# Where the conditioning matmuls of layer 0 stand among the steps of attention

**Profile.** One profiled execution on the slowest core, in us unless ns is written; L12 is line 12 of the kernel. 1 busy time (PEld: TensorE's weight loads), 2 busy tenths in 40 slices (PEclk: granted clock), 3 DMA queues, 4 the chain that ended last, 5 costly groups with the idle time before them and its releaser, 6 DMA issues.

```text
span 2704.4 us, 41883 instructions; the slowest of 8 cores (2690.0 to 2704.4 us)
## 1 busy us (share of the span) xinstructions
PE 2466.1 (91%) x14955; PEld 1081.2 (40%) x15184; DVE 1150.4 (43%) x1552; ACT 1036.4 (38%) x1571; POOL 299.1 (11%) x323
## 2 busy tenths in 40 slices
PE   2888889999999978999999888899999997799998
PEld 1322224444444433444443222344444453344443
DVE  2344445323325665323244445453232656732333
ACT  4455555302224356302254555551031435630224
POOL 1122210000000030000002222000000002100000
PEclk8999979999999988999999999899999997899999
DMA  9754534555534202555448434155553331122322
GB/s 210 157 74 69 69 54 67 93 95 94 94 63 89 59 1 40 103 103 99 78 73 152 56 55 55 20 89 100 97 94 63 61 60 29 32 47 48 59 51 94
DMA packets 136506, 205.99 MB, mean 76 GB/s; under 512 B 73136, under 2 KB 83376, under 8 KB 135536
## 3 DMA queue, kind: packets, MB, share of 16 engines
q0 software_dynamic: 107824, 158.16, 38.0%
q1 hardware_dynamic: 28480, 45.14, 5.1%
HBM read 322.89 MB, written 31.46 MB: 131 GB/s over the span
## 4 chain that ended last, share of the span: by engine, by line
PE 77%; DVE 6%; issue 6%; ACT 5%; DMA 5%; SPq 0%; DVEq 0%; POOL 0%; ACTq 0%; POOLq 0%
PE pp L654 23%; PE ps L654 19%; PE pp L677 6%; PE ps L884 5%; PE pp L1271 3%; PE pp L1003 3%; PE ps L1028 3%; PE ps L677 2%; PE ps L1271 2%; PE pp L1398 2%; PE pp L1237 2%; DVE scr L976 2%; PE ps L582 2%; PE ps L1037 1%; ACT scr L1021 1%
## 5 line engine op out<-in xcount | busy, mean ns | idle before, releaser
L723 DVE TENSOR_TENSOR big<-big 128x512 bf16<-128x512 f32 x384 | 265.7, 692 | 414.5 <-ACT big L721 414.5
L654 PE MATMUL ps<-hTs,ring 128*128 128x512 bf16 x1488 | 338.4, 382 | 13.8 <-ACT hTs L632 8.8
L654 PE MATMUL pp<-hTs,ring 128*128 128x512 bf16 x1520 | 342.9, 380 | 1.9
L654 PE MATMUL pp<-big,ring 128*128 128x512 bf16 x1362 | 304.9, 379 | 2.7 <-ACT big L721 1.2
L419 POOL DMA_DIRECT2D ring<-wall x140 | 99.0, 707 | 1772.1 <-PE ps L654 512.1
L721 ACT ACTIVATE big<-ps 128x512 f32<-128x512 f32 x190 | 113.2, 596 | 471.9 <-PE ps L654 465.1
L575 ACT ACTIVATE scr<-xTs 128x512 bf16<-128x512 f32 x216 | 133.5, 627 | 336.0 <-DVE xTs L693 276.9
L693 DVE SCALAR_TENSOR_TENSOR xTs<-pp,mod,xTs 128x512 f32<-128x512 f32 x156 | 116.7, 750 | 330.6 <-PE pp L654 239.2
L976 DVE TENSOR_TENSOR scr<-pp,scr 128x768 f32<-128x768 f32 (+2 forms) x192 | 174.7, 911 | 141.9 <-PE pp L1009 70.1
L721 ACT ACTIVATE big<-pp 128x512 f32<-128x512 f32 x194 | 115.4, 596 | 296.1 <-PE pp L654 293.1
L884 PE MATMUL ps<-hTs,ring 128*128 128x512 bf16 x666 | 196.7, 390 | 31.3 <-DVE big L902 9.5
(11 more groups left out here) (117 smaller groups left out, 2704.1 us busy)
## 6 DMA issues: line engine op xcount, KB each, us to landing
ring<-wall POOLq DMA_DIRECT2D x140, 1024.0 KB, 10.8
vo<-big SPq DMA_DIRECT2D x48, 256.0 KB, 6.2
kTo<-big SPq DMA_DIRECT2D x48, 256.0 KB, 2.1
scr<-rpbp POOLq DMA_DIRECT2D x64, 128.0 KB, 3.5
scr<-big SPq DMA_DIRECT2D x128, 54.0 KB, 3.8
xTs<-xT SPq DMA_DIRECT2D x3, 2048.0 KB, 18.7
yT<-scr SPq DMA_DIRECT2D x24, 256.0 KB, 2.1
big<-ckT POOLq DMA_DIRECT2D x2, 512.0 KB, 8.9
```

The source lines that it names most:

```text
L654: ins = e.matmul(ps[pi][:, :], lhsT=w[:, kc, fc * fw:(fc + 1) * fw], rhs=src[:, kc, t * 512:(t + 1) * 512], start=(kc == 0), stop=(kc == n ...
L723: P.op("dve", lambda e: e.tensor_tensor(out=hid[:, hc, t * 512:(t + 1) * 512], in0=ta[:, :], in1=ta[:, :], op=ALU.mult), reads=[ta_r], wri ...
```

**Old kernel.**

- median of three runs: 2704.92 us (2704.63 to 2833.44)
- the profiled execution: 2705.91 us, span 2704.4 us
- TensorE matmul busy: 91% of the span
- VectorE, ScalarE, GpSimd busy: 43%, 38%, 11%
- attention of layer 0, pairs 0 to 7: about 125 to 407 us
- of that 160 to 196 us (pair 1): TensorE busy, granted clock: 31.38 of 36.00 us, 0.95
- 370 to 407 us (pair 7, no fills): the same: 31.03 of 37.00 us, 0.55
- loads into the ring: 140 of 1 MB, median 10.8 us from issue to landing

**Reference program.**

```python
def adaln(cond, w, b):
    m = jax.nn.silu(cond) @ w + b          # w is (1024, 6144) per layer
    return jnp.split(m, 6, axis=-1)

for l in range(DEPTH):
    sh1, sc1, g1, sh2, sc2, g2 = adaln(c, w_ada[l], b_ada[l])    # and the same of c_ctx
    h = modulate(rms_norm(x, norm_g[l, 0]), sh1, sc1)
    # attention: q, k, v = h @ w_qkv; softmax(q k^T / 8 + bias) v per head (16 heads of 64); @ w_o
    # latent tokens see an 8-row window of neighbours and 256 cached keys; prompt tokens their own 256
    x = x + g1 * mixer(h)
    h = modulate(rms_norm(x, norm_g[l, 1]), sh2, sc2)
    x = x + g2 * (jnp.square(jax.nn.relu(h @ w_up[l])) @ w_down[l])
```

**Patch.** Three things. The ring's piece for queries and keys is taken when its first part is issued, not when the fills are listed. Each fill carries a mark whether it ends a group, and a step issues no more fills after a marked one. The conditioning pieces of layer 0 leave the ends of the pairs and the end of attention; two each head the fills of pairs 1, 3 and 5, each marked.

The order of use of the ring in the attention of layer 0 changes with that. Before: qk0, ada4, qk1, ada5, qk2, ada6, qk3, ada7, ada8, ada9, o0, o1. After: qk0, ada4, ada5, qk1, ada6, ada7, qk2, ada8, ada9, qk3, o0, o1.

```diff
             def part(k0, k1):
+                if hp // 2 not in qk_slot:
+                    qk_slot[hp // 2] = use_piece("qk", l, hp // 2)
+                s = qk_slot[hp // 2]
...
-            return [lambda k0=k0: part(k0, k0 + 2) for k0 in range(0, 8, 2)]
+            return [(lambda k0=k0: part(k0, k0 + 2), k0 == 6) for k0 in range(0, 8, 2)]
...
             fills = []
+            if ada_q and hp in (1, 3, 5):
+                fills += [(adaln_piece, True)] * 2
             if hp < 7:
...
                     while fills and (nf - len(fills) + 0.5) * nst <= q * nf:
-                        fills.pop(0)()
+                        fn, last = fills.pop(0)
+                        fn()
+                        if last:
+                            break
...
             while fills:
-                fills.pop(0)()
+                fills.pop(0)[0]()
             if hp % 2 == 0 and hp < 7:
                 done_piece()
-            if ada_q and hp % 2 == 0 and hp < 7:
-                adaln_piece()
         for fn in settle(0):
             fn()
-        if ada_q:
-            adaln_piece()
-            adaln_piece()
```

More of the change, by code:

```diff
@@ L872, in qk_group @@
         def qk_group(hp, which, t, pro):
-            if hp // 2 not in qk_slot:
-                qk_slot[hp // 2] = use_piece("qk", l, hp // 2)
-            s = qk_slot[hp // 2]
             fc = 2 * (hp % 2) + which
```

**Estimate beforehand.** TensorE was taken to set the pace in layer 0 attention. The terms: 2705 + 18 (stalls) - 6 (gain) - 1 (bias loads) = 2716 us; predicted 2715 us, range 2700 to 2728.

**Effect.** New time over old: 1.0028, so close to no change.

The changed kernel took 2716.81 us (median of 20 runs) beside 2708.55 us for the kernel before on the same chips: 1.0028 times, 95% interval 1.0015 to 1.0041. That is 8 us slower, where 2715 us, or 10 us slower, had been forecast. The profiled execution took 2714.63 us; its slowest core is core 6, span 2713.1 us.

What follows compares the result with a forecast made beforehand.

Steps and rivals of the forecast that it cites:

- three stalls of 6 us: Layer 0 attention, pairs 1, 3 and 5: step 3 waits for the late query/key load, some 6 us each, 18 us.
- The gain: Layer 0 attention: 14 us removed less 8 us for pieces inside the steps, 6 us; quicker bias loads 1 us more.
- 14 us taken away at the ends of the pairs and of attention: Layer 0: four pair ends of 2.4 us, 9.6 us, and 4.4 us behind pair 7 before the output projection.
- 8 us paid for the six pieces among the steps: Layer 0 attention steps: six conditioning pieces still cost 0.95 us each, with short waits some 8 us in all.
- quicker bias loads: Quicker bias loads were to give 1 us back.
- the gap of 4 us that was forecast: Behind pair 7 of layer 0: two pieces hold the output projection from 403.25 to 407.64, 4.4 us removed.
- A pair's end: End of pair 2, layer 0: from last query/key matmul at 230.8 to next matmuls at 233.2, 2.4 us, counted four times.
- The `break`: Pairs with only 24 fills: no two groups meet in a step, so it hardly acts and layer 2 keeps its time.
- the 0.9955 expected: Pieces among steps, old ring order: ring wait vanishes, layer 0 attention about 326 us against 338, some 12 us faster.
- a lower clock as a possible cost on top: After each stall in layer 0 attention a lower clock may add cost; no size given.

**Why the prediction was right.**

**The main cause.** The change made the kernel 8 us slower (1.0028 times, interval 1.0015 to 1.0041), because its new order of use in the three-slot weight ring makes the load of the next query/key weights start too late. Two conditioning pieces now stand between one query/key piece and the next, so the next is the third behind the old one and goes into the old one's slot. Its load can start only when the old piece is finished, and the first fill that needs it comes about 5 us after that. TensorE waited for the ring three times, 18.3 us in the mean of the cores; before, it never did in this stage. With the same order and places, but the old piece finished seven steps earlier, the wait fell to 1.0 us and the kernel took 0.9963 times the time before. With the order alone, and no piece among the steps, TensorE waited 23.0 us and the kernel took 1.0074 times as long. With the six pieces among the steps in another spread, so that the ring keeps its old order, TensorE never waited for the ring. So the new order is enough for the loss as long as the old piece is finished at the end of its pair, and neither the order nor the places make it where the load can start sooner.

**The size of the wait.** The forecast was three stalls of 6 us: the key copy on GpSimd holds the load back some 2 us after the last matmul on the old piece, the load lands 8.3 to 11.3 us after its issue, and the third step of the next pair asks for it first. Measured on one core: issue 165.06, asked for at 168.20, there at 173.67, a stall of 5.48 us, the other two 6.1 and 6.2; the loads landed 8.0, 8.9 and 9.0 us after issue. Part of the agreement is luck: the loads were as quick as the lower half of the forecast's range or quicker, but TensorE also asked sooner, 3.1 to 3.4 us after the issue and not 4, and the two errors go against each other. The Trainium skill (DMA: Bandwidth & Descriptors, "Anatomy of one DMA — SWDGE (gpsimd) path") fits a transfer as 2.0 us plus its bytes over 436 GB/s; for 1 MB that gives about 4.4 us, an estimate. The trace differs, with 8.0 us and more, and the measurement decides: issued at 233.03 in the trace of before, a load of 4.4 us would have been there at 237.4, and the fill wanted at 237 would hardly have waited.

**Why nothing hides it.** TensorE takes its work in program order. From 168.2 to 173.6 it ran no matmul at all, though scores of the next step stood behind the fill; they came at 175.09. ScalarE, meanwhile, ended its own work and waited. The Trainium skill says the same (TensorE: Matmul & The Clock Gate, "The mechanism"): matmuls start and end in program order, without reordering; the trace agrees, with no matmul in the 5.4 us.

**The gain, mis-sized.** The forecast put the gain at 7 us: 14 us taken away at the ends of the pairs and of attention, 8 us paid for the six pieces among the steps, 1 us from quicker bias loads. Measured, all but the wait gave 12.5 us (the stage went from 337.9 to 343.7 us, 5.8 us longer, less the 18.3). Four terms were off:
- The start of the output projection was left out. Before, its first 3.5 us ran at a granted clock of 0.50 (0.57 on one core), behind two conditioning pieces, of which the second waited 1.65 us for PSUM bank 4, where both gather; without them it starts at 1.00 on every core, and the projection takes 46.3 us instead of 48.3. With these two pieces alone moved away, it did the same: 46.3 us. Together with the gap of 4 us that was forecast, the end of attention gives 6 us.
- A pair's end was put at 2.4 us. Where a piece went away and nothing was put back, behind pair 6, the pair became 2.9 us shorter (34.4 to 31.5).
- The six pieces inside the steps were put at 8 us. If the ends of pairs 0, 2 and 4 were worth 2.9 us each as well, everything that pairs 0 to 5 added besides the wait, the stretches at a lower clock included, comes to about 5.4 us. This split was worked out and not measured by itself.
- The 1 us from quicker bias loads does not show: TensorE's waits for VectorE's additions of the bias were 8.1 us before and 9.2 us after, in the mean of the cores.

By the stage, then, the wait of 18.3 us less a gain of 12.5 and not 7 leaves 5.8 us. The whole kernel is 8 us slower, and the interval of its ratio (4 to 11 us) holds both these 5.8 us and the 10 us forecast: that the time came out so near to the forecast does not bear out the gain, which was put at little more than half its size.

**The `break`.** It was said to do nothing where a pair has 24 fills, and layer 2 to keep its time. From the first matmul of the last two down-projection pieces of layer 1 to the end of the output projection of layer 2 the kernels took 410.7 (before) and 409.1 us (after) in the mean of the cores; no loss is seen there. The `break` was not run by itself.

**What was not foreseen.** Pieces among the steps are not cheap by themselves; their place counts. With the six pieces among the steps and the old order of the ring, the wait was gone, but the kernel took 0.9989 times the time before (0.9977 to 1.0) and not the 0.9955 expected: the first group of fills then ended where VectorE was closing the previous pair, and TensorE's waits for the copies of queries out of PSUM bank 4 rose to 9.4 us in the mean of the cores, from 3.4 in the changed kernel.

**What to carry to other kernels.**

In a ring of n slots that is refilled in order of use, a piece can be loaded only when the piece n places before it is finished, so moving small work that also uses the ring changes how far ahead the other pieces are fetched. For each piece compare two times, both readable before the change: from the end of the piece n places before it to the first use, and from the issue of a load to its landing. Where the first is shorter, finish the old piece sooner or put fewer ring pieces between the two; here seven steps sooner turned a loss of 0.28% into a gain of 0.37%.

**What the runs showed of the hardware that was not expected.**

Behind the stall TensorE ran on at half clock, but the stall is not what brought the clock down. On core 6 of the changed kernel the stretches before the stall, in it, behind it and to the end of the pair (us, busy times, granted clock, DMA share, GB/s), and last a half microsecond out of the first of them:

```profile
163.00:168.20 5.20, 4.29 (x86) 2.59 (x84) 2.98 (x6) 2.22 (x3) 2.16 (x3) 0.94 0.46 92
168.20:173.60 5.40, 0.00 (x0) 0.14 (x2) 1.52 (x2) 2.17 (x3) 0.00 (x0) 0.50 1.16 181
173.60:177.90 4.30, 4.23 (x15) 0.84 (x14) 1.22 (x1) 0.38 (x1) 0.81 (x1) 0.51 0.52 30
177.90:207.60 29.70, 27.24 (x183) 8.86 (x186) 14.13 (x19) 16.37 (x24) 9.55 (x9) 1.00 0.68 111
...
167.50:168.00 0.50, 0.50 (x6) 0.19 (x4) 0.20 (x1) 0.50 (x1) 0.00 (x0) 0.55 0.97 156
```

The clock is at its upper level, 2.4 GHz, up to 167.5. It falls to the lower, 1.2 GHz, with TensorE still busy (0.55), after a gap of 0.90 us and two groups of 32 narrow conditioning matmuls among the scores. It is 0.50 while TensorE stands still and for 4.3 us of full work; then it is 1.00 to the end. With the old piece finished sooner, core 0 has such a stretch at the head of pair 3, right behind the two pieces and with no wait for the ring in it:

```profile
233.20:239.70 6.50, 6.50 (x38) 1.72 (x35) 3.53 (x5) 3.20 (x5) 1.62 (x2) 0.50 0.36 24
```

What brings the clock down there was not tested. The prediction named a lower clock as a possible cost on top. It does not show as one: TensorE's busy time in pairs 0 to 6, times the share of the clock that it was not granted (worked out from slices of 0.5 us, mean of the cores), is 11.1 us before and 10.9 us after. Pairs 1, 3 and 5 together grew by 21.2 us, of which 18.3 are the wait; the other 2.9 us are what the low clock, which moved into these rows from those of pairs 0, 2 and 4, and the fills that moved with it come to, less what became quicker.
